# Gelu values of gathered tokens: one float per index, or one row of 128 floats

## The chip, the core and the metric

The program runs on one core of a Trainium2 chip. The metric is the device time of one execution, in microseconds (us); a lower time is better. Inside the core five engines run their own instruction streams and wait for each other by semaphores: TensorE (PE, matrix products), VectorE (DVE), ScalarE (ACT), GpSimd (POOL) and SyncE (SP). SP and POOL issue the DMAs, which 16 DMA engines carry out. Tiles in on-chip memory have 128 partitions; a "row" of a tile is what one partition holds.

## The reference, cut to what matters

Two layers of a hybrid model are computed for 512 prompt tokens and 8 sequences of 4 sample tokens, 544 tokens in all. Each layer ends in a mixture with 16,384 experts. Per token, 8 heads pick 16 experts each, and the layer adds up their rows of `v_tab`, each weighted by a routing weight times the gelu of a dot product:

```
eidx = top 16 of each of 8 heads, of 128 x 128 experts
g = jax.nn.softmax(best, axis=-1)
act = jax.nn.gelu(jnp.einsum("thkd,td->thk", u_tab[eidx], xb))
return jnp.einsum("thk,thkd->td", g * act, v_tab[eidx])
```

So each token needs 128 gelu values (8 heads by 16) out of 16,384 that could be computed for it.

## The kernel before, in words

The whole of both layers runs from one program, with a loop over the layer on each engine. What comes before the expert part of a layer (projections, three kinds of attention, the merge) is not touched. The expert part goes through these stages, with times of layer 0:

1. **Dots of the "gathered" tokens** (1424 to 1980 us). `expert_dots(hG, TG, ...)`: for 288 tokens (two blocks of 128 and the 32 sample tokens, block names 0, 1 and 4) PE multiplies every one of the 128 tiles of `u_tab` (512 KB each, loaded by SP into a ring of four) with the tokens. ACT takes the gelu (`staged`, line 2190) into one of two staging tiles `SG`, four tiles at a time, and POOL stores each staging tile into the table `gelu_rows` in HBM (line 571). The table then has the gelu of every expert for each of the 288 tokens.
2. **Dots of the "dense" tokens** (1980 to 2424 us). `expert_dots(hD, TD, ...)`: the same 128 tiles again, for the other 256 tokens. ACT takes the gelu into one of eight buffers `GB` (line 2216), and VectorE multiplies it in place onto a matrix `WB` of routing weights (line 1942).
3. **Dense output** (2424 to 2870 us). `out_chunk` (line 1240): PE multiplies the 128 tiles of `v_tab` with `WB`, in eight chunks of 16 tiles. VectorE adds each chunk into the residual (`dense_out`, line 1950).

Beside stages 2 and 3 the gathered tokens are finished. Their token sits on a partition (128 tokens of a block, or the 32 sample tokens four times, once for each pair of heads). Step n of 288 is one expert index per partition: POOL issues an indirect DMA that fetches one row of 1024 floats of `v_tab` per partition (from the copy `v_rows`, line 594) into one of four buffers `ROW`, and VectorE multiplies it by the weight and adds it into PSUM (lines 1829 and 1833). POOL fetches row n+4 only after VectorE has used row n. The weight is the routing weight times the gelu, and the gelu is fetched by `picked_gelu(n)`: an indirect DMA with one 4-byte element per partition (line 580). 64 of these are issued ahead of the first row, and then one ahead of each row until all 288 are out. VectorE multiplies the routing weights on for 32 steps at a time (line 1824).

What sets the order: VectorE runs a written order. In stage 2 it does the multiplication of a tile, and from tile 24 on also rows, at five rows for four tiles (`upto((i_ - 23) * 5 // 4)`). 130 rows are due by the end of stage 2. In stage 3 it does 20 rows ahead of each `dense_out` (18 before the last). After chunk 6 the sums of blocks 0 and 1 are turned back to the layout of the residual: ACT copies each from PSUM (line 1986), PE transposes it (`turned`, line 1249), and VectorE adds it (`gathered_out`, line 1958). Block 4 follows after the last chunk (line 1252).

What waits for whom on the way: PE starts a tile of stage 2 when the gelu of the tile two before is done; ACT starts a gelu when VectorE has freed a `GB` buffer; PE starts stage 3 when VectorE has multiplied all 128 tiles. In the order rows below, `expert_row_used` is the semaphore of used rows, `picked_gelu_loaded` that of landed gelu picks.

Of the kernel before, what the change touches and what calls it, by code (L numbers as in the profile page):

```python
# [19 lines left out]
ALU = mybir.AluOpType  # L20
# [180 lines left out]
def build(nc, a, o):  # L201
# [18 lines left out]
    pcol = sb("pcol", [P, 3])  # L220
# [34 lines left out]
    GB = [AR[:, C_OH + TD * i:C_OH + TD * (i + 1)] for i in range(8)]  # L255
# [12 lines left out]
    gelus = nc.dram_tensor("gelu_rows", [NK * NK * TG, 1], F32, kind="Internal").ap()  # L268
    gstore = gelus.rearrange("(k i j t) o -> k j i (t o)", i=4, j=NK, t=TG)
    HTK = {0: PS[:, 0:2, :], 1: PS[:, 4:6, :], 4: PS[:, 6:8, :]}  # L270
    htk = lambda blk: HTK[blk].rearrange("p a b -> p (a b)")
    YT = {0: AR[:, C_OH:C_OH + DM], 1: AR[:, C_OH + DM:C_OH + 2 * DM], 4: AR[:, C_OH:C_OH + DM]}
# [85 lines left out]
    ag_st = [Sig(f"gelu_rows_stored{b}", 16 * 16) for b in range(2)]  # L358
    el_ld = [Sig(f"picked_gelu_loaded{c}", 16 * TSA) for c in range(NROW // TSA)]
    a_v = Sig("expert_act_ready", NK, 8)  # L360
# [122 lines left out]
    def _(g):  # L483
# [25 lines left out]
        with g.Fori(0, L) as l:  # L509
# [58 lines left out]
            with g.Fori(0, 16) as k:  # L568
                for b in range(2):
                    g.wait_ge(sg_s.sem, sg_s.at(l, k * 2 + (b + 1)))  # L570
                    g.dma_start(gstore[k * 2 + b], SG[b]).then_inc(ag_st[b].sem, 16)  # L571
            for b in range(2):
                g.wait_ge(ag_st[b].sem, ag_st[b].at(l, 16 * 16))
                g.nop(nofuse=True)
# [3 lines left out]
            def picked_gelu(n):  # L578
                blk, k = gathered(n)
                g.indirect_dma_start(DOT[:, GCOL[blk] + k:GCOL[blk] + k + 1], None, gelus,  # L580
                                     bass.IndirectOffsetOnAxis(ap=EIX[blk][:, k:k + 1].bitcast(U32), axis=0)).then_inc(el_ld[n // TSA].sem, 16)

            for n in range(2 * TSA):
                picked_gelu(n)
            g.wait_ge(vn_ld.sem, vn_ld.at(l, 16 * NK))
            g.nop(nofuse=True)
            for n in range(NROW):
                if n + 2 * TSA < NROW:
                    picked_gelu(n + 2 * TSA)
                blk, k = gathered(n)  # L590
                if n >= 4:
# [3 lines left out]
                                     bass.IndirectOffsetOnAxis(ap=IDX[:, GCOL[blk] + k:GCOL[blk] + k + 1], axis=0)).then_inc(row_ld[n % 4].sem, 16)  # L595
        g.wait_ge(y_v.sem, y_v.at(L - 1, 1))
# [8 lines left out]
    def _(pe):  # L605
# [49 lines left out]
        with pe.Fori(0, L) as l:  # L655
# [587 lines left out]
            def turned(n, blk):  # L1243
                pe.wait_ge(ya_s.sem, ya_s.at(l, n + 1))
                pe.nop(nofuse=True)
                for c in range(DC):
                    src = YT[blk][:, c * P:(c + 1) * P]
# [21 lines left out]
    def _(v):  # L1269
# [12 lines left out]
        ts(pcol[:, 1:2], pcol[:, 0:1], float(P), None, ALU.add)  # L1282
# [3 lines left out]
        cp(pcol[:, 2:3], W[1][:, 0:1].bitcast(U32))  # L1286
        v.drain()
        ts(pcol[:, 2:3], pcol[:, 2:3], float(2 * P), None, ALU.add)
# [104 lines left out]
        with v.Fori(0, L) as l:  # L1393
# [421 lines left out]
            def rows(n0, n1):  # L1815

                for n in range(n0, n1):
                    blk, k = gathered(n)
                    buf, act_ = ROW[n % 4], DOT[:, GCOL[blk] + k:GCOL[blk] + k + 1]
                    if n % TSA == 0:  # L1820
                        cols = slice(GCOL[blk] + k, GCOL[blk] + k + TSA)
                        v.wait_ge(el_ld[n // TSA].sem, el_ld[n // TSA].at(l, 16 * TSA))
                        v.nop(nofuse=True)
                        tt(DOT[:, cols], DOT[:, cols], GW[:, cols], ALU.mult)
                        v.drain()
# [97 lines left out]
            v.nop(nofuse=True)  # L1923
            for n, blk in enumerate((0, 1, 4)):
                cp(EIX[blk], IDX[:, GCOL[blk]:GCOL[blk] + (P if blk < NT else TSA)])
                v.drain()
                ts(EIX[blk].bitcast(U32), EIX[blk], float(TG), pcol[:, n:n + 1], ALU.mult, ALU.add)
# [56 lines left out]
    def _(s_):  # L1984
# [23 lines left out]
        with s_.Fori(0, L) as l:  # L2008
# [175 lines left out]
            def staged(k, b, j):  # L2184
                if j == 0:
                    s_.wait_ge(ag_st[b].sem, ag_st[b].at(l, k * 16))
# [145 lines left out]
```

## Time and profile before

| what | value |
|---|---|
| median of three runs | 5776.32 us (5774.11 to 5783.99) |
| the profiled execution: its own time | 5775.13 us |
| its span, first to last instruction | 5773.6 us |
| PE busy | 5487.6 us, 95% |
| DVE / ACT / POOL busy | 2348.3 / 818.1 / 1322.7 us |
| granted TensorE clock, mean | 0.972 |
| DMA, mean over the span | 203 GB/s |

The busy time of the engines is a sum over the whole span. Two layers run one after the other, so each stage above stands twice in the trace, some 2873 us apart.

### The profile page before, as it was taken

The page shows a single profiled execution, that of the slowest core. Times are in us where ns is not written, and L with a number is a line of the kernel's source. Part 1 is how long each engine was busy: PE and PEld are TensorE (multiplying, and loading weights), DVE is VectorE, ACT ScalarE, POOL GpSimd, SP SyncE. Part 2 cuts the span into 40 slices and gives each one's busy share as a digit, 9 for nine tenths or more (in the row PEclk, how much of TensorE's full clock was granted, in tenths as well). Part 3 has the DMA queues.
Part 4 walks back from the last instruction along what each step waited for, and adds up shares of the span by engine and source line. Part 5 has one row for each costly group of instructions (what it writes and reads, how often), then busy time and mean ns, then how long its engine had stood idle before and what let it go on. Part 6 is the DMA issues. An engine that isn't in the chain of part 4 may idle for free.

```text
span 5773.6 us, 85586 instructions
## 1 busy us (share of the span) xinstructions
PE 5487.6 (95%) x29100; PEld 4535.0 (79%) x29100; DVE 2348.3 (41%) x5296; ACT 818.1 (14%) x1578; POOL 1322.7 (23%) x1553
## 2 busy tenths in 40 slices
PE   7999898799999999999999998978999999999998
PEld 5877775578778888888878777756787888888887
DVE  1423324222953345544314233242239432455443
ACT  1112112111123211000011121121011232110000
POOL 0000003200000276765200000031000002777642
PEclk9999999899999999999999999988999999999999
DMA  8872233722544479999788612346224434899996
GB/s 266 244 217 63 83 122 110 239 90 66 177 159 142 145 285 341 343 347 352 276 271 246 196 59 91 125 127 214 80 76 173 161 141 145 300 341 343 349 349 248
DMA packets 642565, 1169.29 MB, mean 203 GB/s; under 512 B 61072, under 2 KB 402064, under 8 KB 641248
## 3 DMA queue, kind: packets, MB, share of 16 engines
q1 hardware_dynamic: 510080, 760.84, 39.6%
q0 software_dynamic: 132192, 404.89, 19.5%
q8 instruction: 140, 2.29, 0.2%
q14 instruction: 153, 1.25, 0.1%
HBM read 1097.92 MB, written 201.82 MB: 225 GB/s over the span
## 4 chain that ended last, share of the span: by engine, by line
PE 88%; issue 3%; DVE 2%; DMA 2%; SPq 1%; POOLq 1%; DVEq 1%; POOL 1%; ACT 0%; ACTq 0%
PE PS L1207 33%; PE PS L1240 15%; PE PS L615 10%; PE PS L719 8%; PE PS L1153 3%; PE PS L846 2%; PE PS L1177 2%; PE PS L1226 2%; PE PS L1172 2%; PE PS L758 1%; DMA arena<-in_ck 1%; POOLq L550 1%; SPq L448 1%; PE PS L638 1%; PE PS L650 1%
## 5 line engine op out<-in xcount | busy, mean ns | idle before, releaser
L1207 PE MATMUL PS<-hT,ring 128*128 128x288 f32 (+1 forms) x8192 | 1902.8, 393 | 5.0 <-ACT arena L1986 5.0
L1207 PEld LDWEIGHTS PS<-hT,ring 128*128 128x128 f32 x8192 | 1548.5, 190 | 313.7 <-issue 5.4
L1240 PE MATMUL PS<-arena,ring 128*128 128x256 f32 x4096 | 884.9, 379 | 3.3 <-DVE arena L1942 3.3
L1240 PEld LDWEIGHTS PS<-arena,ring 128*128 128x128 f32 x4096 | 777.9, 190 | 109.7 <-issue 4.1
L1986 ACT ACTIVATE arena<-PS 128x272 f32<-128x272 f32 (+10 forms) x578 | 325.1, 572 | 2265.1 <-DVEq L1974 661.0
L719 PE MATMUL PS<-hT,ring 128*128 128x272 f32 x2304 | 604.6, 409 | 0.0
L580 POOL DMA_INDIRECT arena<-gelu_rows,hT x512 | 493.5, 964 | 165.2 <-issue 139.7
L719 PEld LDWEIGHTS PS<-hT,ring 128*128 128x128 f32 x2304 | 439.0, 198 | 93.1 <-issue 10.0
L615 PE MATMUL PS<-hT,ring 128*128 128x272 f32 x2048 | 478.1, 393 | 0.0
L1833 DVE SCALAR_TENSOR_TENSOR PS<-arena,PS 128x1024 f32<-128x1024 f32 x282 | 362.8, 1287 | 217.2 <-DMA arena<-v_rows,RO 208.2
L615 PEld LDWEIGHTS PS<-hT,ring 128*128 128x128 f32 x2048 | 385.4, 190 | 77.6 <-issue 0.9
L1833 DVE SCALAR_TENSOR_TENSOR PS<-hT,arena,PS 128x1024 f32<-128x1024 f32 x288 | 370.4, 1286 | 170.5 <-DMA hT<-v_rows,RO 164.0
L571 POOL DMA_DIRECT2D gelu_rows<-arena x64 | 48.2, 753 | 1705.6 <-ACTq L2190 1634.5
L594 POOL DMA_INDIRECT hT<-v_rows,RO x288 | 271.8, 944 | 285.0 <-DVE PS L1833 220.0
L1919 DVE TENSOR_SCALAR arena<-iota,RO 128x128 f32<-128x128 f32 x512 | 149.1, 291 | 406.5 <-PE PS L1226 350.7
L594 POOL DMA_INDIRECT arena<-v_rows,RO x288 | 271.6, 943 | 166.7 <-DVE PS L1833 83.9
L1942 DVE TENSOR_TENSOR arena<-arena 128x256 f32<-128x256 f32 x256 | 108.7, 425 | 391.6 <-ACT arena L2216 391.3
L2188 ACT ACTIVATE arena<-PS 128x288 f32<-128x288 f32 x256 | 105.0, 410 | 767.6 <-PE PS L1207 767.6
L2216 ACT ACTIVATE arena<-PS 128x256 f32<-128x256 f32 x256 | 98.3, 384 | 784.5 <-PE PS L1207 784.5
L1153 PE MATMUL PS<-arena,ring 128*128 128x272 f32 x768 | 179.1, 397 | 1.6 <-ACT arena L1986 1.6
L1920 DVE TENSOR_SCALAR arena<-iota,RO 128x128 f32<-128x128 f32 x512 | 174.6, 341 | 0.2
L1153 PEld LDWEIGHTS PS<-arena,ring 128*128 128x128 f32 x768 | 147.4, 192 | 32.6 <-issue 1.8
(385 smaller groups left out, 4867.2 us busy)
## 6 DMA issues: line engine op xcount, KB each, us to landing
ring<-in_uv SPq DMA_DIRECT2D x768, 512.0 KB, 5.3
ring<-in_wst SPq DMA_DIRECT2D x312, 512.0 KB, 3.8
v_rows<-in_uv SPq DMA_DIRECT2D x256, 512.0 KB, 6.5
gelu_rows<-arena POOLq DMA_DIRECT2D x64, 576.0 KB, 4.0
arena<-in_ck SPq DMA_DIRECT2D x128, 256.0 KB, 5.2
arena<-in_cvv POOLq DMA_DIRECT2D x64, 256.0 KB, 4.0
hT<-in_cvv POOLq DMA_DIRECT2D x64, 256.0 KB, 5.6
gate_tiles<-arena SPq DMA_DIRECT2D x96, 136.0 KB, 2.8
```

The source lines that it names most:

```text
L580: g.indirect_dma_start(DOT[:, GCOL[blk] + k:GCOL[blk] + k + 1], None, gelus, bass.IndirectOffsetOnAxis(ap=EIX[blk][:, k:k + 1].bitcast(U32 ...
L594: g.indirect_dma_start(ROW[n % 4], None, vrows, bass.IndirectOffsetOnAxis(ap=IDX[:, GCOL[blk] + k:GCOL[blk] + k + 1], axis=0)).then_inc(ro ...
L615: i = mm(dst[:, hf, :], w[:, c, :], src[:, c, hf * HT:(hf + 1) * HT], start=(c == 0), stop=(c == DC - 1))
L719: i = mm(PS[:, bank, 0:HT], ring[:, t_ % 4, c, :], hT[:, c, hf * HT:(hf + 1) * HT], start=(c == 0), stop=(c == DC - 1))
L846: i = mm(PS[0:w, bank, ho], lhs[0:w, ho], rhs[0:w, ho], start=True, stop=True)
L1153: i = mm(PS[:, 2 * (m % 4) + hf, 0:HT], ring[:, ys % 4, (4 if st == 1 else 0) + c, :], src[:, c, hf * HT:(hf + 1) * HT], start=(c == 0), s ...
L1207: i = mm(PS[:, 2 + s % 2, 0:n], ring[:, s, c, :], src[:, c, :], start=(c == 0), stop=(c == DC - 1))
L1240: i = mm(PS[:, 2 + b, 0:TD], ring[:, s, j, :], WB[:, row, :], start=(row == 0), stop=(row == NK - 1))
L1833: i = stt(htk(blk), buf, act_, htk(blk), ALU.mult, ALU.add)
L1919: ts(OHJ[b][:, j, :], iota[:, :], ROd[:, 1, t_:t_ + 1], None, ALU.is_equal)
L1920: i = ts(OHI[b][:, j, :], iota[:, :], ROd[:, 0, t_:t_ + 1], ROd[:, 2, t_:t_ + 1], ALU.is_equal, ALU.mult)
L1986: copy = lambda out, in_: act(out, in_, ACT.Copy)
```

## The change

The table `gelu_rows` is laid out in rows of 128 floats, three rows per expert: tokens 0 to 127, tokens 128 to 255, and tokens 160 to 287 (the last holds the 32 sample tokens at its end). A pick is now an indirect DMA that fetches one whole row of 128 floats (512 bytes) per partition, of which the partition needs one float, that of its own token. VectorE picks it out: for four steps at once (a lot) it multiplies the four fetched rows by the identity matrix (for the sample tokens, by a mask `mask4` over their last 32 columns), sums along the row, and multiplies by the routing weights. The fetched rows lie in two buffers `EB` of four picks each, so POOL may run two lots ahead, and waits for VectorE before it fills a buffer again (`el_us`).

Room for `EB` is taken from other tiles: `GB` goes from eight buffers to four, and the copy `YT` of the turned blocks from two to one. With one `YT`, PE's transposes of block 0 are moved ahead of chunk 6, and ACT's copy of block 1 waits for them.

```
-                    g.dma_start(gstore[k * 2 + b], SG[b]).then_inc(ag_st[b].sem, 16)
+                    g.dma_start(gstore[k * 2 + b][:, :, 0:2 * P], SG[b][:, :, 0:2 * P]).then_inc(ag_st[b].sem, 16)
+                    g.dma_start(gstore[k * 2 + b][:, :, 2 * P:3 * P], SG[b][:, :, TG - P:TG]).then_inc(ag_st[b].sem, 16)
...
-            def picked_gelu(n):
-                blk, k = gathered(n)
-                g.indirect_dma_start(DOT[:, GCOL[blk] + k:GCOL[blk] + k + 1], None, gelus,
-                                     bass.IndirectOffsetOnAxis(ap=EIX[blk][:, k:k + 1].bitcast(U32), axis=0)).then_inc(el_ld[n // TSA].sem, 16)
-
-            for n in range(2 * TSA):
-                picked_gelu(n)
+            def picked_gelus(lot):
+                if lot >= 2:
+                    g.wait_ge(el_us.sem, el_us.at(l, lot - 1))
+                    g.nop(nofuse=True)
+                for j in range(4):
+                    blk, k = gathered(4 * lot + j)
+                    g.indirect_dma_start(EB[lot % 2][:, j, :], None, gelus,
+                                         bass.IndirectOffsetOnAxis(ap=EIX[blk][:, k:k + 1].bitcast(U32), axis=0)).then_inc(el_ld[lot % 2].sem, 16)
+
+            picked_gelus(0)
+            picked_gelus(1)
             g.wait_ge(vn_ld.sem, vn_ld.at(l, 16 * NK))
             g.nop(nofuse=True)
             for n in range(NROW):
-                if n + 2 * TSA < NROW:
-                    picked_gelu(n + 2 * TSA)
...
+                if n % 4 == 3 and n // 4 + 2 < NROW // 4:
+                    picked_gelus(n // 4 + 2)
...
+            turned(0, 0)
             out_chunk(3, 0)
-            turned(0, 0)
             turned(1, 1)
...
-                    if n % TSA == 0:
-                        cols = slice(GCOL[blk] + k, GCOL[blk] + k + TSA)
-                        v.wait_ge(el_ld[n // TSA].sem, el_ld[n // TSA].at(l, 16 * TSA))
+                    if n % 4 == 0:
+                        cols, b = slice(GCOL[blk] + k, GCOL[blk] + k + 4), n // 4 % 2
+                        x0, own = (0, ident[:, :]) if blk < NT else (P - TSA, mask4)
+                        v.wait_ge(el_ld[b].sem, el_ld[b].at(l, 64 * (n // 8 + 1)))
                         v.nop(nofuse=True)
+                        picks = EB[b][:, :, x0:P]
+                        tt(picks, picks, bc(own.unsqueeze(1), [P, 4, P - x0]), ALU.mult)
+                        v.drain()
+                        NV.tensor_reduce(DOT[:, cols], picks, AX.X, ALU.add)
+                        v.drain()
                         tt(DOT[:, cols], DOT[:, cols], GW[:, cols], ALU.mult)
-                        v.drain()
+                        v.drain().then_inc(el_us.sem, 1)
...
-                tt(WB[:, i_, :], WB[:, i_, :], GB[i_ % 8], ALU.mult).then_inc(a_v.sem, 1)
+                tt(WB[:, i_, :], WB[:, i_, :], GB[i_ % 4], ALU.mult).then_inc(a_v.sem, 1)
...
-                        s_.wait_ge(a_v.sem, a_v.at(l, k * 8 + (b * 4 + j + 1 - 8)))
-                        act(GB[b * 4 + j], PS[:, 2 + j % 2, 0:TD], ACT.Gelu_apprx_tanh).then_inc(gl_s.sem, 1)
+                        s_.wait_ge(a_v.sem, a_v.at(l, k * 8 + (b * 4 + j + 1 - 4)))
+                        act(GB[j], PS[:, 2 + j % 2, 0:TD], ACT.Gelu_apprx_tanh).then_inc(gl_s.sem, 1)
...
+            s_.wait_ge(yt_mm.sem, yt_mm.at(l, 1))
             gathered_copy(2, 1)
-            s_.wait_ge(yt_mm.sem, yt_mm.at(l, 1))
+            s_.wait_ge(yt_mm.sem, yt_mm.at(l, 2))
             gathered_copy(3, 4)
```

At the program's start VectorE computed three columns of partition numbers and now computes two, one of them the partition number modulo 32 for `mask4`. The index of a pick becomes three times the expert plus the block's number, in place of 288 times the expert plus the token's number.

The order of POOL's instructions from the first picks on, before (`hT` and `arena` ahead of the arrow are the row buffers):

```order
L580 DMA arena<-gelu_rows,hT 128x1 x63
L585 ISA
L580 DMA arena<-gelu_rows,hT 128x1 [waits v_rows_laid]
L594 DMA arena<-v_rows,RO 128x1024
L580 DMA arena<-gelu_rows,hT 128x1
L594 DMA arena<-v_rows,RO 128x1024
L580 DMA arena<-gelu_rows,hT 128x1
L594 DMA hT<-v_rows,RO 128x1024
L580 DMA arena<-gelu_rows,hT 128x1
L594 DMA hT<-v_rows,RO 128x1024
L580 DMA arena<-gelu_rows,hT 128x1
```

The same place of the changed kernel, where line 588 is a pick and line 600 a row:

```order
L588 DMA arena<-gelu_rows,hT 128x128 x7
L593 ISA
L600 DMA arena<-v_rows,RO 128x1024 [waits v_rows_laid]
L600 DMA arena<-v_rows,RO 128x1024
L600 DMA hT<-v_rows,RO 128x1024 x2
L584 ISA
L588 DMA arena<-gelu_rows,hT 128x128 [waits picked_gelu_used]
L588 DMA arena<-gelu_rows,hT 128x128 x3
L598 ISA
L600 DMA arena<-v_rows,RO 128x1024 [waits expert_row_used]
L598 REGISTER_ALU
L600 DMA arena<-v_rows,RO 128x1024 [waits expert_row_used]
```

Picks stood one by one between the rows, without a wait; they now stand four together after every fourth row, behind a wait for VectorE.

PE between chunk 6 and chunk 7 (line 1240 is a tile of a chunk, line 1249 a transpose), before:

```order
L1240 MATMUL PS<-arena,ring 128x256 x7
L1249 MATMUL PS<-ident,arena 128x128 [waits gathered_out_copied]
L1249 MATMUL PS<-ident,arena 128x128 x7
L1249 MATMUL PS<-ident,arena 128x128 [waits gathered_out_copied]
L1249 MATMUL PS<-ident,arena 128x128 x7
L1237 ISA [waits dense_out_added]
```

The same place of the changed kernel, with lines 1248 and 1257:

```order
L1248 MATMUL PS<-arena,ring 128x256 x7
L1257 MATMUL PS<-ident,arena 128x128 [waits gathered_out_copied]
L1257 MATMUL PS<-ident,arena 128x128 x7
L1245 ISA [waits dense_out_added]
```

Eight of the sixteen transposes have left this place; they stand ahead of chunk 6.

VectorE at the second lot (rows 3 and 4; lines 1842 and 1844 are a row, 1831 to 1835 the lot), in the changed kernel:

```order
L1842 REGISTER_ALU [waits expert_row_loaded3]
L1844 SCALAR_TENSOR_TENSOR PS<-hT,arena,PS 128x1024 [waits expert_row_used]
L1831 TENSOR_TENSOR arena<-arena,ident 128x512 [waits picked_gelu_loaded1]
L1833 TENSOR_REDUCE arena<-arena 128x4
L1835 TENSOR_TENSOR arena<-arena,RO 128x4
L1842 REGISTER_ALU [waits expert_row_loaded0]
L1844 SCALAR_TENSOR_TENSOR PS<-arena,PS 128x1024 [waits expert_row_used]
```

Before, only two rows (line 1833) stood here, with nothing between them. The lot is three instructions, ahead of every fourth row.

## Rows read from the trace of the kernel before

**Rows 1.** The page: PE busy, and the chain that ended last by line

```profile
PE 5487.6 (95%) x29100; PEld 4535.0 (79%) x29100; DVE 2348.3 (41%) x5296; ACT 818.1 (14%) x1578; POOL 1322.7 (23%) x1553
PE PS L1207 33%; PE PS L1240 15%; PE PS L615 10%; PE PS L719 8%; PE PS L1153 3%; PE PS L846 2%; PE PS L1177 2%; PE PS L1226 2%; PE PS L1172 2%; PE PS L758 1%; DMA arena<-in_ck 1%; POOLq L550 1%; SPq L448 1%; PE PS L638 1%; PE PS L650 1%
```

**Rows 2.** Busy time by stretch: stretch, length, engines, clock, DMA share, GB/s

```profile
1700.00:1970.00 270.00, 270.00 (x1357) 222.40 (x1356) 108.07 (x455) 83.24 (x113) 10.54 (x14) 1.00 0.40 141
1986.00:2066.00 80.00, 80.00 (x372) 70.44 (x371) 9.78 (x23) 8.83 (x23) 60.22 (x64) 1.00 0.46 153
2100.00:2425.00 325.00, 323.36 (x1499) 284.34 (x1498) 186.42 (x220) 36.09 (x94) 230.00 (x240) 1.00 0.96 346
2645.00:2855.00 210.00, 209.04 (x978) 183.98 (x977) 105.13 (x99) 1.02 (x1) 77.87 (x83) 1.00 0.91 336
```

**Rows 3.** The chain, 2418 to 2430, the start of stage 3: start us, us, what

```profile
2424.86 5.23 PE PS L1240 x23
```

**Rows 4.** The chain at the end of layer 0, same columns

```profile
2812.00 0.48 DVE xT L1950
2812.56 1.03 ACT arena L1986
2813.73 1.06 PE PS L1249 x8
2814.79 55.27 PE PS L1240 x256
2870.16 0.48 DVE xT L1950
```

**Rows 5.** PE by time, the transposes of block 0 between chunks 6 and 7

```profile
2811.73 1.04 PE L1249 MATMUL PS<-ident,arena 128*128 128x128 f32 x8
```

**Rows 6.** The chain at the program's start, same columns as rows 3

```profile
15.02 0.15 DVE pcol L1288
15.25 0.17 DVE arena L1290
```

**Rows 7.** Groups by shape, DVE: count, busy us, mean ns

```profile
L1833 DVE SCALAR_TENSOR_TENSOR PS<-hT,arena,PS 128x1024 f32<-128x1024 f32 x288 | 370.4, 1286 | 170.5 <-DMA hT<-v_rows,RO 164.0 <-issue 1.2 <-DVE PS L1833 0.4
L1942 DVE TENSOR_TENSOR arena<-arena 128x256 f32<-128x256 f32 x256 | 108.7, 425 | 391.6 <-ACT arena L2216 391.3
L1607 DVE TENSOR_TENSOR arena<-ident,arena 128x512 f32<-128x512 f32 x8 | 5.5, 692 | 0.9
L1889 DVE TENSOR_REDUCE arena<-arena 128x32 f32<-128x512 f32 x4 | 2.7, 686 | 0.3
L1824 DVE TENSOR_TENSOR arena<-arena,RO 128x32 f32<-128x32 f32 x18 | 3.4, 188 | 0.0
```

**Rows 8.** What DVE waited for, 2068 to 2425: total us, times, longest

```profile
DVE arena L1942 <- ACT arena L2216: 123.4, 84, 3.1
```

**Rows 9.** The same, 2425 to 2872

```profile
DVE PS L1833 <- DMA arena<-v_rows,RO: 83.7, 59, 3.0
DVE xT L1950 <- PE PS L1240: 66.4, 8, 12.7
```

**Rows 10.** POOL by time: a pick, and the idle gap before it

```profile
2072.24 0.94 POOL L580 DMA_INDIRECT arena<-gelu_rows,hT  x1 [0.30 <-issue]
```

**Rows 11.** All of line 594: from issue to landing, us min/median/max

```profile
DMA to landing us min/median/max: 4.4/6.9/8.8
```

**Rows 12.** DMA, 1986 to 2066: a queue's packets, MB, share of 16 engines

```profile
q0 software_dynamic: 1982, 0.04, 1.8%
```

**Rows 13.** DMA, 2100 to 2425: GB/s in 40 slices, and ring tiles to landing

```profile
GB/s 381 372 355 362 349 361 340 356 323 350 353 322 361 331 353 347 344 349 304 369 352 313 363 315 365 325 339 351 353 352 337 330 357 333 361 335 342 339 329 352
ring<-in_uv SPq DMA_DIRECT2D x94, 512.0 KB, 6.5
```

**Rows 14.** DMA, 2700 to 2800, no picks left: GB/s in 40 slices

```profile
GB/s 302 216 147 383 408 380 326 390 416 387 410 374 406 411 398 362 362 383 354 406 334 149 161 210 128 385 408 416 413 418 380 374 410 369 382 318 347 395 388 411
```

**Rows 15.** DMA, 80 to 330, 90 relayout DMAs of 512-byte runs and 31 tiles

```profile
q1 hardware_dynamic: 99195, 63.56, 86.1%
```

More of the change, by code:

```diff
@@ L219, in build @@
     epsc = sb("epsc", [P, 3])
-    pcol = sb("pcol", [P, 3])
+    pcol = sb("pcol", [P, 2])
     rs8 = sb("rs8", [P, 2, HB])
@@ L254, in build @@
     SG = [AR[:, C_ROW + 4 * TG * i:C_ROW + 4 * TG * (i + 1)].rearrange("p (i t) -> p i t", t=TG) for i in range(2)]
-    GB = [AR[:, C_OH + TD * i:C_OH + TD * (i + 1)] for i in range(8)]
+    GB = [AR[:, C_OH + TD * i:C_OH + TD * (i + 1)] for i in range(4)]
+    mask4 = AR[:, C_DOT + TG + TSA:C_DOT + TG + 2 * TSA]
+    EB = [AR[:, C_OH + 1024 + 512 * i:C_OH + 1024 + 512 * (i + 1)].rearrange("p (k t) -> p k t", k=4) for i in range(2)]
     EIX = {0: hflat[:, DC * T - 2 * P:DC * T - P], 1: hflat[:, DC * T - P:DC * T], 4: AR[:, C_DOT + TG:C_DOT + TG + TSA]}
@@ L357, in build @@
     sg_s = Sig("gelu_rows_staged", 32)
-    ag_st = [Sig(f"gelu_rows_stored{b}", 16 * 16) for b in range(2)]
-    el_ld = [Sig(f"picked_gelu_loaded{c}", 16 * TSA) for c in range(NROW // TSA)]
-    a_v = Sig("expert_act_ready", NK, 8)
+    ag_st = [Sig(f"gelu_rows_stored{b}", 16 * 32) for b in range(2)]
+    el_ld = [Sig(f"picked_gelu_loaded{c}", 16 * NROW // 2) for c in range(2)]
+    el_us = Sig("picked_gelu_used", NROW // 4)
+    a_v = Sig("expert_act_ready", NK, 4)
     rr_mm, rr_s = Sig("routes_t_mm", 2), Sig("routes_t_ready", 2)
@@ L1281, in _ @@
         cp(W[1][:, 0:1].bitcast(U32), pcol[:, 0:1])
-        ts(pcol[:, 1:2], pcol[:, 0:1], float(P), None, ALU.add)
         v.drain()
@@ L1285, in _ @@
         v.drain()
-        cp(pcol[:, 2:3], W[1][:, 0:1].bitcast(U32))
-        v.drain()
-        ts(pcol[:, 2:3], pcol[:, 2:3], float(2 * P), None, ALU.add)
+        cp(pcol[:, 1:2], W[1][:, 0:1].bitcast(U32))
         v.drain()
@@ L1923, in _ @@
             v.nop(nofuse=True)
+            v.wait_ge(oh_mm.sem, oh_mm.at(l, 64))
+            v.nop(nofuse=True)
+            ts(mask4, iota[:, 0:TSA], pcol[:, 1:2], None, ALU.is_equal)
             for n, blk in enumerate((0, 1, 4)):
@@ L1926, in _ @@
                 v.drain()
-                ts(EIX[blk].bitcast(U32), EIX[blk], float(TG), pcol[:, n:n + 1], ALU.mult, ALU.add)
+                ts(EIX[blk].bitcast(U32), EIX[blk], 3.0, float(n), ALU.mult, ALU.add)
             v.drain().then_inc(ex_r.sem, 1)
@@ L2214, in _ @@
                         s_.wait_ge(ring_used[j], tiles_used(l, k * 2 + (G_W + G_U + b)))
-                        s_.wait_ge(a_v.sem, a_v.at(l, k * 8 + (b * 4 + j + 1 - 8)))
-                        act(GB[b * 4 + j], PS[:, 2 + j % 2, 0:TD], ACT.Gelu_apprx_tanh).then_inc(gl_s.sem, 1)
+                        s_.wait_ge(a_v.sem, a_v.at(l, k * 8 + (b * 4 + j + 1 - 4)))
+                        act(GB[j], PS[:, 2 + j % 2, 0:TD], ACT.Gelu_apprx_tanh).then_inc(gl_s.sem, 1)
             def gathered_copy(n, blk):
                 s_.wait_ge(ya_v.sem, ya_v.at(l, n))
-                copy(YT[blk], htk(blk)).then_inc(ya_s.sem, 1)
+                copy(YT, htk(blk)).then_inc(ya_s.sem, 1)
             s_.wait_ge(a_v.sem, a_v.at(l, NK))
             gathered_copy(1, 0)
+            s_.wait_ge(yt_mm.sem, yt_mm.at(l, 1))
             gathered_copy(2, 1)
-            s_.wait_ge(yt_mm.sem, yt_mm.at(l, 1))
+            s_.wait_ge(yt_mm.sem, yt_mm.at(l, 2))
             gathered_copy(3, 4)
```

13 lines of the change are left out of this document (6 added, 7 removed).

## The prediction

> **What bounds the kernel now.** I read the page first, then the busy times by stretch, then the chain at the handovers, and last what VectorE waits for and how full the DMA engines are. The page says that PE is busy 95% of the span and that almost half of the chain is two lines of the expert part, 1207 and 1240 [rows 1]. All that the change touches lies in that part. By stretch, PE is busy all of the time from 1700 to 2855 but for a few us [rows 2], so there is next to nothing to win here; what can be lost is the cover under which everything else runs. The chain shows the few places where PE is not busy: the start of stage 3 at 2424.86 (PE is busy 323.4 of the 325 us that end there, so 1.6 us are missing; [rows 2, 3]), and the handover between chunks 6 and 7 [rows 4, 5]. A chunk of 16 tiles takes 55.27 us [rows 4], so a tile takes 3.45 us. The DMA engines are the second resource to look at: their share is 0.40 to 0.46 before the rows start and 0.91 to 0.96 beside them [rows 2].
>
> **The change, part by part.** The sum is made against the profiled execution's 5775.13 us, which is 1.2 us below the median of the runs, 5776.32.
>
> *Transposes moved on PE.* Before, PE was through with chunk 6 at 2811.73, and did the transposes of block 0 (1.04 us, [rows 5]) while VectorE's `dense_out` and ACT's copy of block 1 ran (2812.00 to 2813.59, [rows 4]). The transposes of block 1 started at 2813.73, 2.0 us after the chunk's end, and chunk 7 at 2814.79. Now the 1.04 us are spent ahead of chunk 6, where nothing has to be waited for (block 0's sum is done after row 149, five chunks earlier), and the 2.0 us stand open: copy and `dense_out` can't start sooner, since both hang on the chunk's end. So PE loses 1.04 us a layer, 2.1 us in all. The bounds: 0 if PE hides it, and 2.0 a layer if the transposes cost as much on their own as the gap.
>
> *The start.* One instruction of VectorE goes from the chain, 15.02 to 15.25 [rows 6]: -0.2 us, once.
>
> *Stores of the gelu table.* One DMA issue more per staging tile, 32 a layer, and a third more bytes. A staging tile is written again eight tiles later and the DMA share is 0.40 there [rows 2]. POOL has little else to do (10.5 us busy in 270). Zero; if the cover were gone, an issue of about 1 us at the last staging tile, ahead of the first pick, which isn't on the path either.
>
> *Picks out of VectorE's hands.* A lot of four costs one product of 512 elements (692 ns), one reduction of 512 (686 ns) and one small product (188 ns at most): 1.57 us [rows 7], with gaps about 1.9 us. The time in which one lot is due is that of 4 rows at five rows for four tiles, 3.2 x 3.45 = 11.04 us. VectorE's work in that time is 3.2 x 0.43 for the tiles, 4 x 1.29 for the rows and now 1.9: 8.4 of 11.04 us. In stage 2 it idled 123.4 us for ACT alone [rows 8], against 32.5 x 1.57 = 51 us of new work; in stage 3 the new work is 39.5 lots, at most 62 us, against 83.7 us of waits for one half of the row buffers alone and 66.4 us for PE [rows 9]. Hidden. What is late if not: the multiplication of tile 127 (PE then starts stage 3 late), and the last row (12.7 us of slack ahead of the last `dense_out`, [rows 9]).
>
> *The order on POOL.* An issue takes 0.94 us plus a gap of 0.30 [rows 10]; a pick is still one issue, so four rows and four picks still take 8 x 1.25 = 10.0 us. But now the picks stand in one block of 5.0 us, behind a wait for VectorE's lot, and the next rows are queued behind them. I follow one lot: let VectorE finish lot k at time 0. POOL issues four picks to 5.0, row 4k+4 at 5.0, the next ones at 6.25, 7.5 and 8.75. A row lands 6.9 us after its issue [rows 11]: at 11.9, 13.2, 14.4 and 15.7. They are due at 11.04, 13.8, 16.6 and 19.3. So the first row of each lot is some 0.9 us late (2.8 at the longest landing, 8.8), and the other three are early. The lag is paid back within the lot and doesn't add up. Row 127, the last one ahead of tile 127's multiplication, is the fourth of its lot, so stage 3 starts in time: zero, bounds -1 to +3 us a layer. The smaller `GB` is hidden by the same count: ACT now waits for the multiplication of four tiles ago, 13.8 us, far more than the lag.
>
> At the front there is a gain for which nobody waits: only 8 picks instead of 64 stand ahead of the rows, so rows 0 to 3 lie ready long before tile 24, where POOL reached its first row at 2068, just as VectorE needed it. This is a head start of one lot.
>
> *The tail.* VectorE has 18 rows between chunk 6 and the end. At 10.0 us for each of three lots with picks to issue, 9 us for the rest and the short lots of the sample tokens (under 1 us each), the last row ends about 2866, and PE's last chunk then ends near 2871. Slack about 5 us, where 12.7 was.
>
> *The DMA engines.* In 11.04 us they must move 3.2 tiles and 4 rows of 0.524 MB and now 4 picks of 0.066 MB: 4.04 MB, or 366 GB/s. Before it was 342. What can they do? With the 4-byte picks beside, the slices of 2100 to 2425 lie between 304 and 381 with a mean of 346 [rows 2, 13], but this was about what was asked for. Without picks, the busy slices of 2700 to 2800 lie at 383 to 418, some 386 on average with their dips [rows 14]. Runs of 512 bytes are dearer than their bytes: the relayout of the first stage moved 90 x 0.524 MB in 215 us less the 42 us that its 31 tiles cost at 386, 273 GB/s [rows 15]. So a lot takes 3.78 MB / 386 + 0.26 MB / 273 = 10.7 us of 11.04, or 11.7 us at 346 GB/s. I take 10.7, since the slices of rows 14 show the same rows and tiles; it fits, by a hair, and the buffers (four rows, four tiles) even out the rest. A ring tile has 3 x 3.45 = 10.4 us to land and took 6.5 [rows 13].
>
> The 4-byte picks alone took 1.8% of 16 engines for 64 of them in 80 us, 0.02 us each [rows 12], yet the engines were fuller beside them (0.96 at 346 GB/s, [rows 2]) than beside rows alone (0.91 at 336). The Trainium skill ("DMA: Bandwidth & Descriptors", Specifications) says that a transfer needs at least 512 bytes to run at line rate and that below it the engine reads, modifies and writes. By it the new picks would cost the engines less than their bytes suggest; the sum stays as it is, but the rival of full DMA engines becomes less likely.
>
> The sum: 5775.13 + 2.1 - 0.2 = 5777.0 for the profiled execution, and 5778 us for the median. A difference under 0.2% (11.5 us) can't be told from no change here.
>
> **The rivals.**
>
> *The lot's round trip (slower).* Place: POOL's wait for `picked_gelu_used`. From one block of picks to the next it takes the landing of row 4k+3, its 1.29 us, the lot's 1.9 and one or two multiplications of 0.43, less 1.25: 9.3 us at a landing of 6.9. But it is 11.2 to 11.6 at 8.8 [rows 7, 11]. Rows are now issued in blocks of four, so the landings may well go that way. It decides from about 11.4 us on, where the head start of 11 us is used up over 32.5 lots. At 11.6: 0.56 x 32.5 - 11 = 7 us late at stage 3 and about 5 us at the end, 12 a layer: 5802 us. Against it: before, VectorE waited 84 times for ACT in stage 2 [rows 8], so it was through with its rows ahead of nearly every tile, and the median landing leaves 1.7 us.
>
> *The DMA engines are full (slower).* If 346 GB/s is all they give beside picks, a lot takes 11.7: 0.63 x 32.5 - 11 = 9.5 us at stage 3, and 158 rows at 2.92 us in stage 3 are 461 us for the 445 there, 16 late: 25 a layer, 5829 us. For it: a share of 0.96 already. Against it: rows 14.
>
> *A ceiling on what HBM gives.* All tiles, rows and picks from 2068 to 2870 are 289 MB. At 360 GB/s, the rate of the fuller slices of rows 13, they need 803 us for 802, and a few us of unevenness would then show, say 5 a layer: 5788 us. Against it: the slices over 383 in rows 14. The Trainium skill (same page, Specifications) gives about 358 GB/s as HBM's limit for one core; the slices of 383 to 418 disagree with it, and by it the time would be this rival's.
>
> *Faster, or not what it says.* If the 4-byte picks held up the engines and now don't, rows and tiles land sooner. But PE has at most 1 to 2 us a layer to give at each handover [rows 3, 4]; for more than 0.2% something outside the expert part would have to move: 5762 us.
>
> **How the numbers follow.** Forecast 74% (5778), ceiling 5% (5788), round trip 12% (5802), full engines 6% (5829), faster 3% (5762). Faster by over 0.2%: 3%. Within 0.2%: 79%. Slower: 18%. The range goes from 5772, the bounds of the unknown costs below, to 5805, which takes in the round trip at its price and leaves out the full engines.
>
> **What would show it.** PE's wait ahead of the transposes of block 1 about 2.0 us, with one group of eight transposes there, and as many ahead of chunk 6. PE busy all through the rest of stages 2 and 3, and its first tile of stage 3 no later than 1 us after the last one of stage 2. Blocks of picks 10.5 to 11 us apart. GB/s near 366 from 2100 to 2425. VectorE waiting for the first row of a lot far more than for the others, and its wait for PE ahead of the last `dense_out` down from 12.7 to about 5 us. Wrong would be: a gap of PE over 3 us at line 1248's first tile (rows late), blocks of picks over 11.4 us apart, ring tiles landing after 10 us, or a wait of PE ahead of the block-4 transposes longer than the 1.8 us of copy and `dense_out`.

## The result, and the profile after

The changed kernel takes 5790.15 us (median; 5778.34 to 5812.73) where the kernel before, run beside it, takes 5776.02 us (5768.32 to 5786.85). The ratio is 1.0025, with a 95% interval of 1.0019 to 1.003: slower by 14 us. That lies inside the range of the prediction (5772 to 5805) but not at its likeliest case (5778, no change that could be told).

The profiled execution shown below is one of the longer ones: 5805.06 us, with a span of 5803.5, against 5775.13 and 5773.6 before. Of these 29.9 us only a part comes from the change, so the places are counted before anything is explained. The page of the changed kernel has the same shape as [rows 1]; what is new is that row fetches and their issue stand in the chain:

```profile
PE 5520.2 (95%) x29100; PEld 4560.9 (79%) x29100; DVE 2541.4 (44%) x5710; ACT 819.1 (14%) x1578; POOL 1376.9 (24%) x1617
PE PS L1215 23%; PE PS L623 10%; PE PS L1248 9%; PE PS L727 8%; DMA hT<-v_rows,RO 7%; PE PS L1161 3%; PE PS L854 2%; PE PS L1185 2%; PE PS L1234 2%; DMA arena<-v_rows,RO 2%; PE PS L1180 2%; POOL arena L588 1%; DVE PS L1844 1%; PE PS L766 1%; PE PS L646 1%
```

Before, the chain had PE's two expert lines and no row fetch. Here 9% of it goes through `v_rows` and about 1% through the issue of picks (line 588): the last link ahead of some of PE's work is no longer PE itself.

Next, PE by time (start us, us, what, and in brackets the idle time ahead of it and what ended it), at the start of stage 3 and around the transposes, layer 0 and then the end of layer 1:

```profile
2435.23 5.05 PE L1248 MATMUL PS<-arena,ring 128*128 128x256 f32 x11 [7.31 <-DVE arena L1956]
2769.55 1.04 PE L1257 MATMUL PS<-ident,arena 128*128 128x128 f32 x8
2827.68 1.06 PE L1257 MATMUL PS<-ident,arena 128*128 128x128 f32 x8 [1.84 <-ACT arena L2000]
...
5717.61 1.94 PE L1257 MATMUL PS<-ident,arena 128*128 128x128 f32 x8 [3.40 <-ACT arena L2000]
5719.34 56.21 PE L1248 MATMUL PS<-arena,ring 128*128 128x256 f32 x256
```

PE started stage 3 in layer 0 7.31 us after its last tile of stage 2, where it was 1.6 us before [rows 2, 3]; in layer 1 it was 8.7 us. PE waits for VectorE's multiplication of the tile, which stands behind row 127. In layer 0 all that comes after is as forecast; in layer 1 the handover between chunks 6 and 7 is late by another 1.6 us as well (3.40 for 1.84).

The account, by the starts of the same instructions in both traces:

| stretch | before, us | after, us | difference |
|---|---|---|---|
| layer 0, start of stage 3 less start of the expert part | 1000.09 | 1005.75 | +5.7 |
| layer 0, from there to the transposes of block 1 | 388.87 | 392.45 | +3.6 |
| layer 0, from there to those of block 4 | 58.16 | 58.16 | 0 |
| layer 1, the same three | 1000.08, 388.88, 58.16 | 1007.12, 393.34, 59.78 | +7.0, +4.5, +1.6 |

That is 22.4 us in the expert parts. The other 7.5 us lie in untouched code: layer 0's expert part starts at 1429.48 and not 1424.77, layer 1 needs another 4.1 us for the same instructions ahead of its expert part, and e3 below, with the same code up to layer 0's expert part, started it at 1440.58. So they are taken as the spread between executions. How the 14 us of the median fall on the places isn't known, since the execution shown lost more than that. The 22.4 fall into 2.1 us for the moved transposes (two times 1.04), 12.7 us at the start of stage 3, 1.6 us at chunk 6 of layer 1, and some 6 us in stretches where PE does the same work but at a lower granted clock. That last part is seen in the stretches of layer 0 around the gap (stretch, its length, busy us of PE, PEld, DVE, ACT and POOL with their instructions, then PE's granted clock, DMA share, GB/s):

```profile
2100.00:2425.00 325.00, 325.00 (x1508) 286.10 (x1507) 221.08 (x296) 36.48 (x95) 224.31 (x233) 1.00 0.97 361
2424.70:2434.60 9.90, 3.23 (x15) 2.49 (x14) 6.31 (x9) 0.69 (x2) 6.77 (x7) 0.79 1.00 389
2435.30:2450.00 14.70, 14.70 (x56) 12.46 (x57) 8.73 (x10) 0.00 (x0) 10.65 (x12) 0.82 0.69 233
2450.00:2500.00 50.00, 50.00 (x234) 44.01 (x233) 31.68 (x34) 1.02 (x1) 35.32 (x38) 1.00 0.99 376
```

After the gap PE is busy all the time, yet the clock granted is 0.82 in the mean of 14.7 us and back at 1.00 behind them. In finer stretches it is 0.50 from 2435.3 to 2438 (the lower of the two levels, 1.2 for 2.4 GHz), 0.55 to 2441 and 1.00 from there on. That is about 0.18 x 14.7 = 2.6 us on top of the gap, close to the 2.5 that the table has beyond the transposes. In layer 1 the table has 4.46 - 1.04 - 1.56 = 1.9 us behind the gap of 8.67 us, and 1.6 us behind the one of 3.40 us, where the clock was 0.50 during the transposes.

### The profile page after: what moved, and what is told of

Same layout as the page of the kernel before. It is cut to its first block, busy times and chain, and to the rows that moved or that the text cites. A ratio compares the mean times of both kernels' runs of the same rounds, so it can differ in the third digit from the quotient of the medians.

```text
span 5803.5 us, 87085 instructions
## 1 busy us (share of the span) xinstructions
PE 5520.2 (95%) x29100; PEld 4560.9 (79%) x29100; DVE 2541.4 (44%) x5710; ACT 819.1 (14%) x1578; POOL 1376.9 (24%) x1617
## 4 chain that ended last, share of the span: by engine, by line
PE 74%; DMA 10%; issue 5%; DVE 4%; POOL 2%; DVEq 2%; SPq 1%; ACT 0%; POOLq 0%; ACTq 0%
PE PS L1215 23%; PE PS L623 10%; PE PS L1248 9%; PE PS L727 8%; DMA hT<-v_rows,RO 7%; PE PS L1161 3%; PE PS L854 2%; PE PS L1185 2%; PE PS L1234 2%; DMA arena<-v_rows,RO 2%; PE PS L1180 2%; POOL arena L588 1%; DVE PS L1844 1%; PE PS L766 1%; PE PS L646 1%
```

## Why rows were late: the theory and its rivals

Two views show where row 127 lost its time. First POOL by time, one block of picks in stage 2 of the changed kernel, and the row issues around it:

```profile
2201.52 0.95 POOL L588 DMA_INDIRECT arena<-gelu_rows,hT  x1 [0.92 <-DVEq L1836]
2202.78 0.97 POOL L588 DMA_INDIRECT arena<-gelu_rows,hT  x1 [0.30 <-issue]
2204.05 0.95 POOL L588 DMA_INDIRECT arena<-gelu_rows,hT  x1 [0.30 <-issue]
2205.30 1.08 POOL L588 DMA_INDIRECT arena<-gelu_rows,hT  x1 [0.30 <-DVE PS L1844]
2206.68 0.94 POOL L600 DMA_INDIRECT arena<-v_rows,RO  x1 [0.30 <-issue]
...
2210.53 0.94 POOL L600 DMA_INDIRECT hT<-v_rows,RO  x1 [0.30 <-issue]
2211.82 0.95 POOL L588 DMA_INDIRECT arena<-gelu_rows,hT  x1 [0.35 <-issue]
```

The block waits for VectorE's lot (0.92 us here), takes 5.2 us, and then four rows are issued back to back; the next block starts 10.3 us after this one. Second, what VectorE (DVE) and POOL waited for from 2068 to 2430, still the changed kernel (total us, times, longest us):

```profile
DVE PS L1844 <- DMA arena<-v_rows,RO: 68.5, 38, 4.5
DVE PS L1844 <- DMA hT<-v_rows,RO: 26.4, 40, 1.8
DVE arena L1956 <- ACT arena L2230: 15.1, 10, 3.1
...
POOL arena L588 <- DVEq L1836: 86.1, 16, 69.1
```

Before, VectorE had waited 84 times, 123.4 us, for ACT in this stage [rows 8]: it was through with its rows and waited for the next tile. Now only 10 waits, 15.1 us, are of that kind. It is late nearly always, and what it waits for are rows.

The blocks of picks from 2099.87 to 2424.63 are 30 starts, 29 intervals: 11.20 us in the mean, 10.0 to 13.3 each, where 11.04 are due. 0.16 x 29 is 4.6 us, and 7.31 less the usual 1.6 is 5.7. The two intervals ahead of these, 11.56 and 12.57 us, are as long (11.55 and 12.58) in e2 below, which started stage 3 in time. In layer 1 the same 29 intervals have 11.26 us in the mean: 6.4 us, for 7.0 us later.

My first theory of the cause was the round trip of a buffer through POOL's queue: a row buffer that VectorE has freed isn't filled again until the block of picks ahead of it on POOL, itself behind a wait, is through. The rivals: the 512-byte picks take DMA time (or a ceiling on bandwidth is met); the selection is too much work for VectorE; the rows simply start too late (five in four tiles from tile 24). All of them end in the same late row, so each was taken away alone.

## The experiments

Each figure is the median, and the ratio to the kernel before on the same chip with its 95% interval. That kernel took 5777.56 us beside e1 to e4 and 5778.46 us beside e5 to e8. "Wait at stage 3" is PE's idle time ahead of its first tile of stage 3 in layer 0.

**Picks one by one, behind the row's own wait (e1_interleave).**

```
-                if n % 4 == 3 and n // 4 + 2 < NROW // 4:
-                    picked_gelus(n // 4 + 2)
...
                     g.wait_ge(row_us.sem, row_us.at(l, n - 3))
+                if n + 4 < NROW:
+                    picked_gelu(n + 4)
```

> The changed kernel with its picks issued one by one again: the pick for step n+4 stands right ahead of row n, behind row n's own wait, and only 4 picks stand ahead of the first row. Same bytes, same VectorE work. Theory A (the DMA engines are full: 366 GB/s wanted, 361 moved, so a lot of four takes 11.25 us for 11.04): the order of the picks changes nothing, PE again waits 6 to 9 us for the last multiplication of stage 2, time about 5790 us. Theory B (the block of four picks and the wait for the lot make the first rows of each lot late, and with them the round trip): PE's wait at the start of stage 3 falls to about 1.6 us, the rows' landing falls from 7.3 to about 6.9 us, and the time to about 5779 us. Theory C (VectorE's 1.57 us per lot): no change, 5790 us.

5807.17 us, ratio 1.0053 [1.0041, 1.0065]: slower still. PE's waits in layer 0:

```profile
PE PS L1253 <- ACT arena L1996: 8.4, 1, 8.4
PE PS L1244 <- DVE arena L1952: 6.6, 1, 6.6
```

The wait at stage 3 stays, and one of 8.4 us comes at chunk 6. That looks like a blow to the theory of the order, but POOL's rows say what the edit did:

```profile
2304.85 0.94 POOL L584 DMA_INDIRECT arena<-gelu_rows,hT  x1 [0.76 <-DVE PS L1840]
2306.09 0.94 POOL L598 DMA_INDIRECT arena<-v_rows,RO  x1 [0.30 <-issue]
```

VectorE frees a buffer (line 1840), and POOL issues a pick and only then the row: 1.24 us stand in every row's round trip. The block was gone but the mistake was not. Rows landed sooner than in the changed kernel (6.8 us in the median of 2100 to 2420, for 7.3), and no pick waits for a lot here; neither helped. So the theory becomes: what matters isn't block or single, it is whether picks stand between a freed buffer and its refill.

**Picks of 4 bytes in the same blocks (e2_picks_4_bytes).** Each pick fetches one float, so the weights aren't the reference's; waits, lots and VectorE's work are those of the changed kernel. The index is still three times the expert plus the block's number but now counts floats, so all picks also come from the first 0.2 MB of the table (3 x 16,384 floats) and not from all of its 25 MB.

```
+    gelus1 = gelus.rearrange("r t -> (r t)").unsqueeze(1)
...
-                    g.indirect_dma_start(EB[lot % 2][:, j, :], None, gelus,
+                    g.indirect_dma_start(EB[lot % 2][:, j, 0:1], None, gelus1,
```

> The changed kernel with picks of one 4-byte element in place of 128 floats, in the same blocks of four, with the same waits and the same work on VectorE (the remaining 127 columns hold old data, so the weights are not the reference's). Theory A (DMA engines full): the 0.26 MB per lot are gone, lots come every 11.0 us or faster, PE waits about 1.6 us at the start of stage 3, time about 5779 us. Theory B (blocks and wait): nothing changes, 5788 to 5790 us. Theory C (VectorE's work per lot): 5790 us.

5778.8 us, ratio 0.9999 [0.999, 1.0007]: the loss is gone. But it isn't far away. A row landed in 6.6 us (median; 7.3 in the changed kernel, 6.9 before), 30 blocks of picks started 11.04 us apart, exactly as due, and the waits are:

```profile
DVE arena L1957 <- ACT arena L2231: 14.5, 10, 3.1
...
PE PS L1258 <- ACT arena L2001: 5.4, 1, 5.4
```

VectorE waited for ACT no more often than in the changed kernel, so it kept no lead, and in layer 0 the handover at chunk 6 came 3.6 us late (5.4 less 1.84). Only the picks' transfers were changed, and the loop came just to its limit. Whether the fewer bytes or the smaller part of the table shorten the landing isn't separated.

**No selection (e3_no_selection).** The product with the identity and the sum are left out; the first float of each fetched row is taken, so the weights aren't the reference's.

```
-                        tt(picks, picks, bc(own.unsqueeze(1), [P, 4, P - x0]), ALU.mult)
-                        v.drain()
-                        NV.tensor_reduce(DOT[:, cols], picks, AX.X, ALU.add)
-                        v.drain()
-                        tt(DOT[:, cols], DOT[:, cols], GW[:, cols], ALU.mult)
+                        tt(DOT[:, cols], picks[:, :, 0], GW[:, cols], ALU.mult)
```

> The changed kernel without the product with the identity and without the sum on VectorE: a lot is only the product with the routing weights, taken from the first float of each fetched row (so the weights are not the reference's). DMAs and their order are the same. Theory C (VectorE's 1.4 us per lot lengthens the round trip): PE's wait at the start of stage 3 falls to about 2 us, time about 5780 us. Theory A (DMA engines full): time about 5789 us, since VectorE only waits longer for rows. Theory B (blocks on POOL): in between, 5784 us, since the lot's 1.4 us are part of the round trip.

5781.23 us, ratio 1.0004 [0.9995, 1.0013]; wait at stage 3 1.6 us, blocks 11.03 us apart, 364 GB/s moved beside the picks. What VectorE waited for, 2068 to 2430:

```profile
DVE arena L1952 <- ACT arena L2226: 62.3, 44, 3.1
```

So the bytes alone don't cost the time either: with all of them moved, and POOL's order as in the changed kernel, 1.4 us less of VectorE's work in each lot gives back the slack, and VectorE waits for ACT 44 times for 10.

**Rows from tile 8 on (e4_rows_from_tile_8).** The same loop with less asked of it in stage 2: 13 rows in 12 tiles.

```
-                if i_ >= 24:
-                    upto((i_ - 23) * 5 // 4)
+                if i_ >= 8:
+                    upto((i_ - 7) * 13 // 12)
```

> The changed kernel with VectorE's rows of stage 2 spread over tiles 8 to 127 (13 rows for 12 tiles) in place of tiles 24 to 127 (5 for 4); 130 rows are due at the end of the stage as before. A lot is then due every 12.7 us in stage 2 in place of 11.04, at 338 GB/s. All three theories say that the wait at the start of stage 3 goes (to about 1.6 us), since the demand is what is lowered, so this measures what the lateness in stage 2 costs in all: time about 5780 us. If the loss comes from elsewhere (the moved transposes, stage 3, the next layer), it stays at 5788 us or more.

5782.9 us, ratio 1.0011 [1.0002, 1.0019]. The wait at stage 3 is down to 1.6 us. Behind it, where rows have the pace of before, PE waited at the handover of chunks 6 and 7:

```profile
2819.38 1.94 PE L1257 MATMUL PS<-ident,arena 128*128 128x128 f32 x8 [3.26 <-ACT arena L2000]
```

In layer 1 this wait was 3.1 us. So the late start was a matter of pace in stage 2, and a slower pace there leaves stage 3 on the edge; the time is above the kernel before's, if by 0.1% only.

**Picks ahead of the row's wait (e5_picks_ahead).** The bytes, the selection and the pace of the changed kernel; only POOL's order differs. Pick n+4 is issued ahead of the wait for row n's buffer, and the lot is waited for at every fourth row only. With it picks run one lot ahead and not two, and 4 of them stand ahead of the first row and not 8.

```
+                if n % 4 == 0 and n:
+                    g.wait_ge(el_us.sem, el_us.at(l, n // 4))
+                if n + 4 < NROW:
+                    picked_gelu(n + 4)
                 if n >= 4:
                     g.wait_ge(row_us.sem, row_us.at(l, n - 3))
...
-                if n % 4 == 3 and n // 4 + 2 < NROW // 4:
-                    picked_gelus(n // 4 + 2)
```

> The changed kernel with its picks one by one, each AHEAD of the wait of the row that it stands at (the first of a lot behind the wait for VectorE's lot), as the kernel before had them; the run before this one had them behind the row's wait, where each pick's 1.25 us lay in the round trip of a row. Bytes and VectorE's work as in the changed kernel. Theory B (the order on POOL lengthens a row's round trip; bytes and selection only add to it): a buffer's turn is landing 7.3 + 1.29 + at most one pick 1.25 + one multiplication 0.43, 10.3 us for 11.04; PE waits 1.6 us at the start of stage 3, time about 5780 us. Theory A (366 GB/s are not to be had): the wait at stage 3 stays at 5 to 9 us and the time at 5788 us or more.

5774.69 us, ratio 0.9997 [0.9988, 1.0006]. The whole loss is gone. First what VectorE and PE waited for (VectorE from 2068 to 2430, PE in layer 0), then POOL by time, then two stretches with the columns of the stretches above:

```profile
DVE arena L1955 <- ACT arena L2229: 67.7, 49, 3.1
DVE PS L1843 <- DMA hT<-v_rows,RO: 27.3, 22, 2.1
DVE PS L1843 <- DMA arena<-v_rows,RO: 2.5, 6, 0.6
...
PE PS L1256 <- ACT arena L1999: 1.8, 1, 1.8
PE PS L1247 <- DVE arena L1955: 1.6, 1, 1.6
...
2203.34 0.94 POOL L584 DMA_INDIRECT arena<-gelu_rows,hT  x1 [0.30 <-issue]
2204.59 0.95 POOL L601 DMA_INDIRECT hT<-v_rows,RO  x1 [0.31 <-issue]
...
2210.20 0.94 POOL L584 DMA_INDIRECT arena<-gelu_rows,hT  x1 [2.17 <-DVEq L1835]
...
2100.00:2420.00 320.00, 320.00 (x1484) 281.71 (x1483) 222.67 (x298) 35.60 (x93) 222.93 (x233) 1.00 0.99 366
2500.00:2760.00 260.00, 260.00 (x1207) 228.87 (x1206) 157.90 (x171) 0.00 (x0) 182.96 (x193) 1.00 0.99 372
```

49 waits for ACT stand where there were 10: VectorE leads again, though not as often as in the kernel before (84). The waits for the half `arena` of the row buffers, 68.5 us in the changed kernel, are 2.5 us. PE has no wait over 1.84 us behind the start of stage 2 in either layer. Rows also landed in 7.1 us (median; 8.6 at the longest) for the 7.3 and 10.4 of the changed kernel. And the DMA engines moved the 366 GB/s that the full pace wants for 320 us, and 372 for 260 us of stage 3.

**The same with rows from tile 8 (e6_ahead_from_tile_8).** Both edits together, to see whether more slack gives more time.

```
-                if i_ >= 24:
-                    upto((i_ - 23) * 5 // 4)
+                if i_ >= 8:
+                    upto((i_ - 7) * 13 // 12)
```

> Picks ahead as in the run before this one, and VectorE's rows of stage 2 from tile 8 on (13 for 12 tiles). Both theories: stage 2 has spare in plenty, so PE waits 1.6 us at the start of stage 3. Theory B: stage 3 is in time too, PE's wait ahead of block 1's transposes is 1.84 us and theirs take 1.06 us; time 5778 us, that is the kernel before plus the 2.1 us of the moved transposes. Theory A: stage 3 wants 366 GB/s as well, so the wait ahead of block 1's transposes stays at 3 us or more and the time at about 5783 us, as with rows from tile 8 alone.

5777.98 us, ratio 0.9999 [0.999, 1.0007]. VectorE's waits for ACT rise to 121.2 us (67.7 in e5), and PE gets nothing of it: its waits were 1.6 and 1.8 us already. There is no more to win here, and no version beats the kernel before by more than can be measured.

**The kernel before with four gelu buffers (e7_before_gb4).**

```
-    GB = [AR[:, C_OH + TD * i:C_OH + TD * (i + 1)] for i in range(8)]
+    GB = [AR[:, C_OH + TD * i:C_OH + TD * (i + 1)] for i in range(4)]
...
-                        s_.wait_ge(a_v.sem, a_v.at(l, k * 8 + (b * 4 + j + 1 - 8)))
+                        s_.wait_ge(a_v.sem, a_v.at(l, k * 8 + (b * 4 + j + 1 - 4)))
```

> The kernel BEFORE with one part of the change alone: four gelu buffers for ACT in stage 2 in place of eight. The multiplication of four tiles ago is 13.8 us old when ACT needs its buffer, and VectorE was never that late there. All theories: no change, 5776 to 5778 us. A rival that puts the loss down to the smaller GB would have it at 5785 us or more.

5775.93 us, ratio 0.9996 [0.9987, 1.0005]: no cost. VectorE's wait for ACT is 130.6 us, 87 times, against 123.4 and 84 [rows 8].

**The kernel before with one copy buffer and the moved transposes (e8_before_one_yt).**

```
                     out_chunk(d, b)
-            out_chunk(3, 0)
             turned(0, 0)
+            out_chunk(3, 0)
             turned(1, 1)
```

> The kernel BEFORE with another part of the change alone: one YT buffer, block 0's transposes ahead of chunk 6, ACT's copy of block 1 behind them. In the trace: eight transposes ahead of chunk 6, then a wait of 1.84 us ahead of the other eight, and chunk 7 starts 4.1 us after chunk 6's end in place of 3.06 less the 1.04 spent earlier: 1.04 us a layer, 2.1 us in all, about 5778 us, which the runs can hardly tell from no change.

5782.25 us, ratio 1.001 [1.0002, 1.0019]. PE by time:

```profile
2765.84 1.04 PE L1249 MATMUL PS<-ident,arena 128*128 128x128 f32 x8
2766.71 55.42 PE L1240 MATMUL PS<-arena,ring 128*128 128x256 f32 x256
2823.97 1.06 PE L1249 MATMUL PS<-ident,arena 128*128 128x128 f32 x8 [1.84 <-ACT arena L1986]
```

One group of eight ahead of chunk 6, one behind a wait of 1.84 us: the picture that the sum was made from. Its 2.1 us (0.04%) lie in the interval; the middle of the interval is higher, but e5 and e6 have the same transposes at 0.9997 and 0.9999, so nothing larger is read into it. Why e8's median is 7.6 us above e5's, which contains its edit, stays open. PE's waits in the two traces are the same from stage 2 on, and of the 9.5 us between their profiled executions 6.5 lie ahead of layer 0's expert part, in untouched code.

## Why the prediction was right or wrong

The time is in the range, but the forecast of the likeliest case, with 74% on it, has the mechanism wrong. It had no loss from late rows; 79% was put on a change under 0.2%, and the measured one is 0.25% with an interval of 0.19 to 0.3. The range holds it only because it had been drawn out to a rival with a chance of 12%. That is luck more than insight.

**Right.** *The transposes*: 1.04 us a layer, and a wait of 1.84 us where about 2.0 was given. *The gelu buffers*: nothing (e7). *The DMA engines*: "it fits, by a hair" held, since e5 moved all of it. The sum's 10.7 us for 4.04 MB is 377 GB/s at full engines; e5 moved 366 and 372 at a share of 0.99. *The size of the selection*: 684, 686 and 163 ns an operation, 1.53 us a lot for the 1.57 of the sum. *Little to win*: the best order (e5) equals the kernel before.

**Wrong: the order on POOL, priced at zero.** The step says that the first row of a lot is 0.9 us late, that "the lag is paid back within the lot and doesn't add up", and that stage 3 starts in time. Measured: the lots came 11.20 us apart and not 11.04, the lag did add up, and stage 3 started 5.7 and 7.0 us later. e5 shows that the order alone is enough to end the loss: with bytes, selection and pace unchanged, the ratio goes from 1.0025 to 0.9997, some 16 us. e1 has the same single picks on the other side of the row's wait and loses 30 us. Two things in that step were off.

First, its start. It lets VectorE finish lot k on time and then checks whether the rows land in time. But the next lot can be finished only after those rows, and the next block waits for that. The loop has to be closed, as the prediction's own first rival did: from block to block, with the landing that four rows issued back to back really have. Rows took 7.3 us in the median and up to 10.4 in stage 2 (6.9 and 8.8 over the whole of the kernel before [rows 11]). At 7.3 the rival's sum of 9.3 us becomes 9.7; at 8.8 it is 11.2 to 11.6, and it is the late ones among four that VectorE has to wait for, since it takes them in order. A mean of 11.20 lies between.

Second, the "head start of one lot" of 11 us, by which the rival was allowed 11.4 us before it decided. Little of it is seen. Four rows ahead is simply what four buffers hold in the steady state; and the first block in the loop stood 69.1 us in its wait for lot 0, so the fifth row was issued only at 2080.74. In the kernel before it was issued at 2078.47, in a layer that had begun 4.7 us sooner: the lead was 2.4 us, not 11. With next to no head start the rival decides from little over 11.04 us on. So it had the mechanism and the place right at a chance of 12%, and its point of decision wrong by some 0.3 us. Its price (12 a layer, 5802) is near the 10 a layer of the profiled execution beyond the transposes, (22.4 - 2.1) / 2, but by two errors that cancel: it took 11.6 us a lot for the measured 11.20, and took 11 us of head start off that were hardly there. At 11.20 its own formula gives no loss. And the median has 14 us in all, (14.1 - 2.1) / 2 = 6 a layer, half of its price.

**Why three other edits also cured it.** The loop was over its limit by 0.16 of 11.04 us. Whatever gives back more than this ends the late start of stage 3: 0.7 us of landing (e2), 1.4 us of VectorE's lot (e3), a slower pace (e4). None of these is "the" cost; read alone, each would have convicted a different part. VectorE's wait for ACT doesn't tell them apart: it was 10 times in e2, but 44 in e3, 49 in e5 and 63 in e4. So the loss comes from the sum of landing, selection and queue, and no run names one of them as the cause. What sets the order apart is that e5, alone of the four, takes nothing away: the same bytes, the same work and the same pace, and no loss.

**The DMA rivals.** Both fall as they were put. Full engines at 346 GB/s and the ceiling at 360 would have kept e5 from 366 and 372. The Trainium skill ("DMA: Bandwidth & Descriptors", Specifications) gives about 358 GB/s as HBM's limit for one core; with this core alone at work e5's trace is above it, 372 GB/s over 260 us.

**Hidden selection.** "Hidden" is only half right. VectorE has the time, but the selection stands in the loop that refills the buffers, and there it counts: without 1.4 of its 1.9 us the loop was in time (e3). Work on an engine that idles is free only if nobody waits in its queue behind it.

**The tail.** VectorE's wait for PE ahead of the last `dense_out` was put at about 5 us; it was 9.76 in layer 0 of the changed kernel and 11.61 with e5, for 12.7 before [rows 9]. The estimate was too careful by 5 us. In layer 1 of the changed kernel a handover was late all the same, but at chunk 6, not in the tail: 3.40 us ahead of the transposes. That place was named among the things to look for only through its 2.0 us.

**A term that was missing.** A gap of PE costs more than itself: 2.5, 1.9 and 1.6 us behind the gaps of 7.31, 8.67 and 3.40 us, some 6 us of the 22.4 in the profiled execution.

**What stays open.** e1's 5807 us fit 1.24 us more in each row's trip, but why its waits are 6.6 us at stage 3 and 8.4 at chunk 6 in layer 0, and 2.8 and 10.3 in layer 1, isn't shown. e5 changed three things at once: the side of the wait, single picks for blocks, and one lot ahead for two. With e1 beside it the side of the wait is the one that counts among single picks, but a block ahead of the wait wasn't run. Nor is it separated how much e5 gains by the shorter queue and how much by shorter landings (8.6 us at the longest for 10.4).

## What to carry to other kernels

Where one queue both refills buffers and does something else, put the something else ahead of the wait for the buffer: one by one it cost nothing there (e5), and behind the wait it cost 30 us (e1). Count everything between "buffer freed" and "refill issued" as part of the round trip. To see whether such a loop holds its pace, add up the whole round from one event to the same event again, with the landing times as they spread, and compare with what is due; a margin of a few tenths of a us adds up over thirty rounds. When removing any one of several parts cures a loss, it is their sum that is over the limit, and none of these runs names the cause. Look then for an edit that keeps all the work, and count how often the waiting engine is ahead, since a run without loss (e2, 10 waits) can still be at the edge.

## What the runs showed of the hardware

After the gap of 7.31 us the granted clock was 0.82 over the next 14.7 us of unbroken work, and 1.00 behind them. Shorter gaps already show in the next instructions: the eight transposes took 1.04 us with no gap ahead of them and 1.06 us after 1.84 us, but 1.94 us after 3.26 (e4), 3.40 (the changed kernel) and 8.43 us (e1). Those after 3.40 us ran at a granted clock of 0.50, which is 1.2 for 2.4 GHz.

An indirect DMA of 128 pieces kept POOL for 0.94 to 0.95 us plus a gap of 0.30 whether the pieces had 4 bytes or 512. The rows beside them landed in 6.6 us with 4-byte picks (e2, from a small part of the table) and in 7.3 us with 512-byte picks, both in blocks. With 512-byte picks issued singly it was 6.8 us (e1) and 7.1 us (e5), so the order of the issues counts as well as the bytes.
